# Adding squares on VectorE ahead of TensorE's column sums: four blocks at a time in eight norms, and outputs to queries in the first mixer

## The edit

In the eight norms of `PAIRED`, VectorE's adds go on by one level: each odd block gets the one before it added, and blocks 3 and 7 then get the sum of the pair before them. TensorE sums two blocks, 3 and 7, where it summed four. VectorE makes six adds where it made four, and the second-level add waits for VectorE's own first-level ones. In the first mixer a new function, `squares_added`, adds the outputs' squares to the queries' squares in place, four times 128 x 512, and `out_norms` does one matmul of ones over the result instead of two.

```diff
     def add_square(norm, k):
 
         if norm in PAIRED:
-            if k % 2 == 0:
+            if k % 4 < 3:
                 return
-            te.wait_ge(s.paired, 4 * PAIRED[norm] + k // 2 + 1)
+            te.wait_ge(s.paired, 2 * PAIRED[norm] + k // 4 + 1)
         else:
             te.wait_ge(s.squared, 8 * NORM[norm] + k + 1)
-        last = mm(m.WRK[:, 3, 0:S], ones, m.squares[:, k, :], k == (norm in PAIRED), k == DK - 1)
+        last = mm(m.WRK[:, 3, 0:S], ones, m.squares[:, k, :], k == (3 if norm in PAIRED else 0), k == DK - 1)
...
             rows = slice(4 * q, 4 * q + 4)
-            mm(bank.rearrange("p (h t) -> p h t", h=4), ones, g.q[:, rows, g.tokens(a)], True, False)
-            te.wait_ge(s.o_squared, 2 * a + q + 1)
-            mm(bank.rearrange("p (h t) -> p h t", h=4), ones, g.v[:, rows, g.tokens(a)], False, True
+            te.wait_ge(s.o_added, 2 * a + q + 1)
+            mm(bank.rearrange("p (h t) -> p h t", h=4), ones, g.q[:, rows, g.tokens(a)]
                ).then_inc(s.o_norms, 1)
...
-        te.wait_ge(s.q_squared, 1)
         out_norms(0, 0, m.ACC[:, 2, :])
         out_norms(0, 1, m.ACC[:, 3, :])
...
     def pair_sums(norm):
+
         for k in range(1, DK, 2):
             ve.wait_ge(s.squared, 8 * NORM[norm] + k + 1)
-            ve.tensor_tensor(m.squares[:, k, :], m.squares[:, k - 1, :], m.squares[:, k, :], ALU.add
-                             ).then_inc(s.paired, 1)
+            ve.tensor_tensor(m.squares[:, k, :], m.squares[:, k - 1, :], m.squares[:, k, :], ALU.add).then_inc(*own.up())
+            if k % 4 == 3:
+                ve.wait_ge(*own.now())
+                ve.tensor_tensor(m.squares[:, k, :], m.squares[:, k - 2, :], m.squares[:, k, :], ALU.add
+                                 ).then_inc(s.paired, 1)
...
+        def squares_added(a, q):
+
+            sums = g.q[:, 4 * q:4 * q + 4, g.tokens(a)]
+            ve.wait_ge(s.q_squared, 1)
+            ve.wait_ge(s.o_squared, 2 * a + q + 1)
+            ve.tensor_tensor(sums, sums, g.v[:, 4 * q:4 * q + 4, g.tokens(a)], ALU.add).then_inc(s.o_added, 1)
+
...
         less_state(0, m.WRK[:, 0, :])
         less_state(1, m.WRK[:, 3, :])
+        squares_added(0, 0)
+        squares_added(0, 1)
         solved(1, 0, m.WRK[:, 1, :])
         solved(1, 1, m.WRK[:, 2, :])
...
         by_gate(1, 0, m.WRK[:, 0, :])
+        squares_added(1, 0)
         by_gate(1, 1, m.WRK[:, 3, :])
+        squares_added(1, 1)
         low_slot()
```

More of the change, by code:

```diff
@@ L251, in __init__ @@
         self.o_sum, self.o_squared, self.o_gated = new("outputs_summed"), new("outputs_squared"), new("outputs_by_gate")
+        self.o_added = new("squares_added")
         self.q_squared, self.o_norms, self.o_rooted = new("queries_squared"), new("output_norms"), new("output_root_inverse")
```

## What the kernel has to compute

```python
def rms_norm(x, w):
    xf = x.astype(jnp.float32)
    y = xf * lax.rsqrt(jnp.mean(xf * xf, axis=-1, keepdims=True) + EPS)
    return (y * w.astype(jnp.float32)).astype(x.dtype)

def l2norm(x):
    xf = x.astype(jnp.float32)
    return xf * lax.rsqrt(jnp.sum(xf * xf, axis=-1, keepdims=True) + EPS)
...
def gdn_mixer(cols, conv_w, a_log, dt_bias, norm_w):
    ...
    o = gated_delta_rule_chunked(heads(l2norm(q)), heads(l2norm(k)), heads(v.astype(jnp.float32)),
                                 heads(g), heads(beta))
    o = jnp.swapaxes(o, 1, 2)
    o = rms_norm(o, norm_w) * jax.nn.silu(z.astype(jnp.float32))
```

## The kernel as it stood

| | |
|---|---|
| median of 3 executions | 2097.53 us (2094.34 to 2103.11) |
| profiled execution, its time | 2100.97 us |
| its span | 2099.7 us |
| TensorE matmul busy | 2042.7 us (97%), x16494 |
| VectorE busy | 1429.4 us (68%), x2205 |
| ScalarE busy | 1042.3 us (50%), x1626 |
| granted TensorE clock, mean | 0.986 |
| chain that ended last, by engine | PE 88%, DVE 8%, ACT 2%, DMA 1%, issue 1% |

### Profiler output for the unedited kernel

How to read it: one execution, slowest core, us unless ns; L and a number is a source line. 1 busy time by engine, 2 the same in 40 slices (tenths; PEclk the granted TensorE clock), 3 DMA queues, 4 the chain that set the end, 5 groups by cost and what they waited for, 6 DMA issues and landing times.

```text
span 2099.7 us, 38261 instructions
## 1 busy us (share of the span) xinstructions
PE 2042.7 (97%) x16494; PEld 1991.9 (95%) x16508; DVE 1429.4 (68%) x2205; ACT 1042.3 (50%) x1626; POOL 149.2 (7%) x230
## 2 busy tenths in 40 slices
PE   8999999999999999999999999879999999999999
PEld 7999899999998999999999998669999999999999
DVE  5787558887735688887777778746666555555554
ACT  5554455455645544554454445544445444555443
POOL 0005001110000011101101110300000000000000
PEclk9999999999999999999999999999999999999999
DMA  6441158884532588868868884235774555343553
GB/s 249 158 144 61 52 207 305 302 300 171 202 120 102 213 314 304 300 224 314 306 249 304 304 306 160 101 121 199 256 256 163 194 186 184 142 158 142 184 186 132
DMA packets 74388, 434.40 MB, mean 207 GB/s; under 512 B 8419, under 2 KB 8435, under 8 KB 34156
## 3 DMA queue, kind: packets, MB, share of 16 engines
q1 hardware_dynamic: 46460, 329.69, 43.1%
q0 software_dynamic: 27472, 100.69, 14.4%
q10 hardware_dynamic: 288, 1.57, 0.2%
HBM read 430.86 MB, written 1.06 MB: 206 GB/s over the span
## 4 chain that ended last, share of the span: by engine, by line
PE 88%; DVE 8%; ACT 2%; DMA 1%; issue 1%; SPq 0%; ACTq 0%; DVEq 0%
PE WRK L525 58%; PE ACC L525 28%; DVE low L1910 2%; DMA raw<-in_weights 1%; DVE AR L1932 1%; DVE PROJ L2074 1%; DVE XL L1927 1%; ACT high L1277 1%; DVE MRING L1981 0%; ACT AR L1776 0%; ACT AR L1679 0%; DVE X L1967 0%; DVE SIDE L2179 0%; DVE AR L2177 0%; ACT RINV L1303 0%
## 5 line engine op out<-in xcount | busy, mean ns | idle before, releaser
L525 PE MATMUL WRK<-XH,high 128*128 128x256 f32 x3312 | 954.6, 288 | 27.6 <-DVE XL L1927 26.8
L525 PE MATMUL WRK<-XL,high 128*128 128x256 f32 x3312 | 944.9, 285 | 0.0
L525 PE MATMUL WRK<-XH,low 128*128 128x256 f32 x3312 | 944.7, 285 | 0.0
L1910 DVE TENSOR_TENSOR low<-raw,high 128x1024 fp32r<-128x1024 f32 x618 | 732.9, 1227 | 266.8 <-ACT high L1277 266.3
L1277 ACT ACTIVATE high<-raw 128x1024 fp32r<-128x1024 f32 x618 | 617.9, 1048 | 256.7 <-DMA raw<-in_weights 162.6
L525 PEld LDWEIGHTS WRK<-XH,high 128*128 128x128 f32 x3312 | 643.9, 194 | 37.6 <-issue 25.9
L525 PEld LDWEIGHTS WRK<-XL,high 128*128 128x128 f32 x3312 | 644.2, 194 | 1.5 <-issue 1.2
L525 PEld LDWEIGHTS WRK<-XH,low 128*128 128x128 f32 x3312 | 643.7, 194 | 0.0
L525 PE MATMUL ACC<-HIDH,high 128*128 128x256 f32 x1232 | 351.0, 285 | 1.1 <-DVE HIDL L1995 1.1
L525 PE MATMUL ACC<-HIDH,low 128*128 128x256 f32 x1232 | 348.6, 283 | 0.0
L525 PE MATMUL ACC<-HIDL,high 128*128 128x256 f32 x1232 | 348.6, 283 | 0.0
(11 more groups left out here) (312 smaller groups left out, 1706.5 us busy)
## 6 DMA issues: line engine op xcount, KB each, us to landing
raw<-in_weights SPq DMA_DIRECT2D x309, 1024.0 KB, 4.9
MRING<-in_wmod POOLq DMA_DIRECT2D x184, 512.0 KB, 5.2
cst<-in_cst SPq DMA_DIRECT2D x1, 1536.0 KB, 17.7
PROJ<-bias_line POOLq DMA_DIRECT2D x1, 1536.0 KB, 8.1
SIDE<-in_mem SPq DMA_DIRECT2D x4, 256.0 KB, 3.9
X<-in_x SPq DMA_DIRECT2D x1, 1024.0 KB, 12.6
SIDE<-in_mem POOLq DMA_DIRECT2D x1, 1024.0 KB, 5.3
SIDE<-in_ctx ACTq DMA_DIRECT2D x1, 1024.0 KB, 8.3
```

The lines of the kernel that those rows point to most:

```text
L525: return te.matmul(out, lhsT, rhs, start=start, stop=stop, **kw)
L1910: last = ve.tensor_tensor(m.low[:, n % RAW, cols], m.raw[:, n % RAW, cols], m.high[:, n % HIGH, cols].bitcast(F32), ALU.subtract)
```

## Measured

Change in run time: -0.44%.

The changed kernel takes 2089.94 us (median of 7 runs, 2088.64 to 2093.07); the kernel before 2100.12 us (median of 7, 2094.34 to 2103.11). The ratio is 0.9956, with a 95% interval of 0.9944 to 0.9967: 0.0044 x 2100.12 = 9.2 us faster, and somewhere between 6.9 and 11.8 us (the two medians lie 10.2 us apart).

The account below looks back on a forecast made before the run. TensorE, busy 97% of the span and holding 88% of the chain of waits, was taken as the bound. Norms 3.6 us plus mixer 3.4 less 0.3 at attn gave about 7 us, 0.3%: 2090.5 us, between 2086 and 2097.

Parts of the forecast that it names:

- At most 10.8 us are to be had: Whole kernel: 20 matmuls of ones removed, 3.6 us from four in the mixer and 7.2 us from 16 in the norms.
- The mixer gives nearly all of its 3.6 us: First mixer: nearly 3.4 us gained, as VectorE's two extra adds fit behind the states' subtraction while TensorE still solves.
- Beside ctx nothing is gained: Norm at ctx: TensorE already waits 0.55 us for VectorE's low hidden part; arriving 0.9 us earlier, it waits longer.
- beside mem1 perhaps half is kept: Norm at mem1: may keep half of its 0.9 us, counted within about 3.6 us from five norms.
- For hc the 0.9 us are lost: Norm at hc: TensorE runs at VectorE's pace, idle 0.18 us before a product, so its 0.9 us are lost.
- At attn the 0.9 us are not gained and 0.3 may be lost: Norm at attn: sums feed a chain TensorE awaits for 3.07 us; 0.9 us not gained, perhaps 0.3 lost.
- The adds were also priced: VectorE at attn: four adds take 1.43 us, the six were to take about 2.15 us.
- The other norms keep 0.9 us each, x2 perhaps half: Five norms left after ctx, hc and attn: 0.9 us each, x2 and mem1 perhaps half, about 3.6 us together.
- Final, counted at 0.9: Norm at final: among the five norms left, not among those that may keep half, so its 0.9 us whole.
- 3.4 and 3.3: Whole sum: nearly 3.4 us in the mixer; in the norms about 3.6 us less 0.3 lost at attn.
- The strongest rival: Added VectorE work delays copies, splits and low parts; TensorE waits about what it saved plus 3 us: about 2101 us.

## Review

### Why the prediction was right in its sum and wrong at several of its norms

The change takes 20 float32 matmuls of ones from TensorE, which is busy 97% of the span, and gives VectorE 20 adds, which find room. The kernel went from 2100.12 to 2089.94 us, ratio 0.9956 (0.9944 to 0.9967), about 9 us. **The main cause is TensorE's time for those 20 matmuls:** with VectorE's adds kept and the 20 matmuls put back the kernel took 2099.36 us, ratio 0.9994 (0.9984 to 1.0004), as slow as the kernel before beside it (2099.15 us). The forecast was 2090.5 us (2086 to 2097), made against the median of the first three runs of before, 2097.53 us, so it meant 7 us; the gain measured is 6.9 to 11.8 us, with 7 at its lower edge. That 2090.5 and 2089.94 lie so close is in part luck: over seven runs the kernel before came out 2.6 us slower, and the gain was larger by about as much.

Below, a kernel's lead is how much earlier than in the kernel before the same product starts; a stretch runs from one product to another that both kernels have.

- *At most 10.8 us are to be had (3.6 in the mixer, 7.2 in the norms).* Right: the busy time of these matmuls fell by 10.3 us in the profile.
- *The mixer gives nearly all of its 3.6 us, since VectorE's wide adds fit.* Right: its stretch is 3.47 us shorter in the changed kernel (162.27 to 158.80 us) and just as short with the mixer's part alone; with the adds kept and the matmuls back it is 162.24 us.
- *Beside ctx nothing is gained, as TensorE already waits 0.55 us for the low hidden part behind the sums; beside mem1 perhaps half is kept.* Right for ctx, wrong for mem1, which gave nothing either: the same wait of 0.55 us stood there unread, at 480.46 us in the kernel before. The chain to that hidden part starts ahead of the sums. In both kernels VectorE works without a pause through the end of the last up projection and the sums, on convolution, memory and weights (470.52 to 479.35 us before), and only then are that hidden part's high and low parts made. All of it comes 4.99 us earlier in the changed kernel, the convolution ahead of it (473.46 and 468.47) as the low part itself (479.89 and 474.90), so the wait grew by what the sums shrank. Timeline of TensorE in the changed kernel, around mem1 and ctx:

```profile
467.29 1.03 PE L526 MATMUL WRK<-AR,cst 128*128 128x256 f32 x4
...
475.47 0.35 PE L526 MATMUL ACC<-HIDH,high 128*128 128x256 f32 x1 [1.41 <-DVE HIDL L1998]
...
874.68 1.03 PE L526 MATMUL WRK<-AR,cst 128*128 128x256 f32 x4
...
882.86 0.36 PE L526 MATMUL ACC<-HIDH,high 128*128 128x256 f32 x1 [1.41 <-DVE HIDL L1998]
```

- *For hc the 0.9 us are lost, as TensorE runs at VectorE's pace behind it.* This step failed. TensorE does run at VectorE's pace there in both kernels, but the lead over the kernel before grew by 0.86 us on the way: the last product in that rhythm starts at 1286.11 before and at 1279.21 after, a lead of 6.90 us, where it was 6.04 at hc's sums (1268.10 and 1262.06). VectorE's own work there begins behind a rounding of weights on ScalarE that waits for TensorE to free a buffer. Timeline of TensorE and ScalarE, first before, then after:

```profile
1268.10 1.89 PE L525 MATMUL WRK<-AR,cst 128*128 128x256 f32 x8
...
1275.84 2.01 ACT L1277 ACTIVATE high<-raw 128x1024 fp32r<-128x1024 f32 x2 [2.89 <-PE ACC L525]
...
1286.11 0.39 PE L525 MATMUL WRK<-XH,high 128*128 128x256 f32 x1 [0.18 <-DVE XL L1927]
```

```profile
1262.06 1.03 PE L526 MATMUL WRK<-AR,cst 128*128 128x256 f32 x4
...
1268.94 2.01 ACT L1276 ACTIVATE high<-raw 128x1024 fp32r<-128x1024 f32 x2 [2.02 <-PE ACC L526]
...
1279.21 0.39 PE L526 MATMUL WRK<-XH,high 128*128 128x256 f32 x1 [0.17 <-DVE XL L1930]
```

  ScalarE waits 0.87 us less, and the whole chain of rounding, splitting and norm moves forward with TensorE: at this rounding the lead is already 6.90 us. A wait for VectorE at the end of a chain did not show that VectorE set the time at its start.

- *At attn the 0.9 us are not gained and 0.3 may be lost.* Right in kind, and the loss was twice that: from hc's last waiting product to attn's first it is 12.26 us before, 12.88 after, and 12.27 with attn left in pairs. The two extra adds alone delay the chain by 0.79 us (the run with the matmuls put back), and the shorter sums return only 0.17 of that, since TensorE waits for each second-level add. The adds were also priced a little low, 2.15 us for the six; they took 2.35 (1283.06 to 1285.41), against 1.43 for the four. In the changed kernel TensorE waits twice for the second-level adds, 0.97 and 0.43 us, and then 3.06 us for the chain of root, norm and split:

```profile
1284.34 0.70 PE L526 MATMUL WRK<-AR,cst 128*128 128x256 f32 x2 [0.97 <-DVE AR L1925]
1285.46 0.70 PE L526 MATMUL WRK<-AR,cst 128*128 128x256 f32 x2 [0.43 <-DVE AR L1925]
1292.09 0.36 PE L526 MATMUL WRK<-XH,high 128*128 128x256 f32 x1 [3.06 <-DVE XL L1930]
```

- *The other norms keep 0.9 us each, x2 perhaps half.* Right for mix0 (0.87) and mix1 (0.85), too low for x2: the lead grew by 0.87 us there, from 5.17 at its sums to 6.04 at hc's. Final, counted at 0.9, missed: from its sums to x2's sums it is 168.75 us before and 168.64 after, a gain of 0.11. TensorE there awaits a root that ScalarE takes only once a hidden part has come from VectorE, and VectorE does its adds first, then the split of a slot of weights and that hidden part. Timeline of VectorE and ScalarE before:

```profile
902.14 1.43 DVE L1922 TENSOR_TENSOR AR<-AR 128x256 f32<-128x256 f32 x4
903.59 2.36 DVE L1910 TENSOR_TENSOR low<-raw,high 128x1024 fp32r<-128x1024 f32 x2
906.23 0.42 DVE L1991 TENSOR_TENSOR AR<-AR,WRK 128x256 f32<-128x256 f32 x1 [0.28 <-ACT AR L1388]
...
913.04 0.42 ACT L1305 ACTIVATE RINV<-RINV 128x256 f32<-128x256 f32 x1
```

  and of VectorE, ScalarE and TensorE after:

```profile
899.35 2.35 DVE L1909 TENSOR_TENSOR low<-raw,high 128x1024 fp32r<-128x1024 f32 x2
901.62 0.41 DVE L1994 TENSOR_TENSOR AR<-AR,WRK 128x256 f32<-128x256 f32 x1
...
908.42 0.42 ACT L1304 ACTIVATE RINV<-RINV 128x256 f32<-128x256 f32 x1
...
908.89 0.39 PE L526 MATMUL WRK<-XH,high 128*128 128x256 f32 x1 [0.49 <-ACT RINV L1304]
```

  The final norm's sums begin 5.06 us earlier (906.69 and 901.63), the root only 4.62 (913.04 and 908.42): VectorE's adds had pushed the split back until the hidden part no longer waited for ScalarE but for VectorE itself. TensorE runs into the root and waits 0.49 us, a wait it did not have. In the run with the matmuls put back the same stretch is 168.75 us again: the adds alone cost nothing here, they only kept TensorE from using its shorter sums.

By the traces the stretches with changed work give 6.4 us: 3.47 in the mixer and 2.9 in the norms, where the forecast had 3.4 and 3.3. That the norms' sum came out so near is luck, as the misses nearly cancel: hc and x2 gave 1.3 us more, mem1, final and attn 1.6 less. The strongest rival, that VectorE's added work holds TensorE back by all that is saved, came true only at attn (0.62 us slower instead of 0.86 faster) and at final (0.11 us faster instead of 0.86). The timed 9.2 us is larger than the 6.4 us. Part of that is the clock: the mean granted clock was 0.9874 in the 7 runs after and 0.9866 in 22 runs before, worth 1.2 us at 1.5 us for 0.001, the slope among runs of one kernel. The rest, 1.6 us, is within the interval. In the two profiled executions 1.05 us of such a rest is one wait behind attn, 5.41 us before and 4.36 after, ahead of which ScalarE rounds a slot of weights that landed later in the one before. Whether the change itself has a part in that or in the better clock was not settled.

### What to carry to other kernels

On an engine that is busy all the time, price what is removed stretch by stretch: it comes back whole where no wait follows or where the chain awaited starts behind it (mix0 gave 0.87 us with a wait of 0.99 us behind its sums in both kernels), and not at all where the chain began earlier. Follow such a chain to its start before writing a gain off: here one of them (hc) started at TensorE itself and moved with it, while two (mem1, ctx) started ahead of the removed work. Work moved to an engine with idle time was free here unless it stood in a chain that the busy engine awaits, as at attn and final. With mem1, ctx and attn left in pairs the kernel took 2089.82 us against 2089.94, so those three were worth nothing.

### What the runs showed of the hardware

A float32 matmul of ones over 512 columns took 0.90 us as part of a series (3.6 us for four, 1.88 for two) and one over 256 columns 0.43 us more in a series (1.89 us for four, 1.03 for two), while VectorE's add took 0.68 us over 128 x 512 values and 0.42 over 128 x 256.

Executions of one kernel differ with the granted clock. The 22 runs of the kernel before spread over 7.4 us (2097.15 to 2104.58), nearly as much as the whole gain, with mean clocks of 0.984 to 0.988, and among the runs of one kernel (63 runs of six kernels) 0.001 more went with 1.5 us less. A stretch's length between two shared products repeats far better than the time of the kernel: the mixer's was 162.27, 162.23 and 162.24 us in three kernels with the old number of matmuls, and 158.80 in two with the new.
